# Another order of work in a recurrent prompt loop, and a last stage with four buffers

### What does this kernel compute?

```python
def step(S, inp):
    rt, wt, kt, vt, at, bt = inp
    sa = jnp.einsum('bhij,bhj->bhi', S, at)
    S = S * wt[:, :, None, :] + sa[..., None] * bt[:, :, None, :] + vt[..., None] * kt[:, :, None, :]
    return S, jnp.einsum('bhij,bhj->bhi', S, rt)
...
y = x * lax.rsqrt(jnp.mean(x * x, axis=-1, keepdims=True) + eps) * norm_out
```

### What was edited?

In `store_y` ScalarE only squares. VectorE does both factors in one scalar_tensor_tensor that reads PSUM and writes the output rows; it forms the mean of block i+1 ahead of the scaling of block i. PSUM and the output rows have four buffers.

In `rwkv_prompt` the same operations stand in another order in four streams:

```diff
 # store_y
+    BUF = 4
-        pt = ph.ps("pt", [P, 2, KD, P])
-        rows_sb = ph.sb("rows", [P, 2, D])
+        pt = ph.ps("pt", [P, BUF, KD * P])
+        rows_sb = ph.sb("rows", [P, BUF, D])
...
-                act.wait_ge(rooted, i + 1)
-                if i >= 2:
-                    act.wait_ge(out[i % 2], 16 * (i // 2))
-                act.activation(rows_sb[:rows, i % 2, :], pt[:rows, i % 2].rearrange("p k t -> p (k t)"),
-                               ACT.Copy, scale=rstd[:rows, i:i + 1]).then_inc(scaled, 1)
...
+                dve.scalar_tensor_tensor(rows_sb[:rows, i % BUF, :], pt[:rows, i % BUF], rstd[:rows, i:i + 1],
+                                         gb[:rows, :], ALU.mult, ALU.mult).then_inc(done, 1)
+            dve.wait_ge(gain_in, 16)
+            mean(0)
+            for i in range(N):
+                if i + 1 < N:
+                    mean(i + 1)
+                scale(i)
 # rwkv_prompt, TensorE
+                if old:
+                    first_rhs(t - 1)
                 if now:
                     product(t, 0)
-                if old:
-                    first_rhs(t - 1)
-                if new:
-                    turn_low(t + 2)
-                if now:
                     join(t, 0)
                 if gone:
                     turn_y(t - 2)
                 if new:
-                    lowrank(t + 2)
+                    turn_low(t + 2)
                 if old:
                     solve(t - 1)
+                if new:
+                    lowrank(t + 2)
                 if now:
                     product(t, 1)
 # ScalarE
+                if old:
+                    copy_u0(t - 1)
                 if now:
                     copy_product(t, 0)
-                if old:
-                    copy_u0(t - 1)
 # GpSimd
+                if now:
+                    level(t, 1)
                 if nxt:
                     level(t + 1, 0)
                 if new:
                     root_k(t + 2)
-                if nxt:
-                    level(t + 1, 1)
-                if new:
                     bonus(t + 2)
 # VectorE
-                if new:
-                    sum_k(t + 2)
                 if now:
                     add_join(t, 0)
                 if new:
+                    sum_k(t + 2)
                     add_rank(t + 2)
...
                 if old:
                     centre(t - 1)
-                    next_state(t - 1)
                 if now:
                     mask2(t, 0)
+                if old:
+                    next_state(t - 1)
+                if new:
+                    tilde(t + 2)
+                if now:
+                    mask2(t, 1)
+                    mask2(t, 2)
+                if old:
+                    variance(t - 1)
+                if now:
+                    add_join(t, 2)
                 if has(t + 3):
                     add_low(t + 3)
                 if new:
-                    tilde(t + 2)
-                if now:
-                    add_join(t, 2)
-                    mask2(t, 1)
-                    mask2(t, 2)
-                if new:
                     sum_bonus(t + 2)
-                if old:
-                    variance(t - 1)
                 if has(t + 3):
                     gate_low(t + 3)
```

More of the change, by code:

```diff
@@ L528, in store_y, with rows_of @@
         ss, ms, rstd = (ph.sb(n, [P, NT + 1]) for n in ("ss", "ms", "rstd"))
-        gain_in, turned, squared, meaned, rooted, scaled, done = (
-            ph.sem(n) for n in ("gain_in", "turned", "squared", "meaned", "rooted", "scaled", "done"))
-        out = [ph.sem(f"out{b}") for b in range(2)]
+        gain_in, turned, squared, meaned, rooted, done = (
+            ph.sem(n) for n in ("gain_in", "turned", "squared", "meaned", "rooted", "done"))
+        out = [ph.sem(f"out{b}") for b in range(BUF)]
         block = ph.block()
         N = NT + 1
+        def rows_of(i):
+            return P if i < NT else NS
         @block.sync
@@ L538, in _ @@
             for i in range(N):
-                rows = P if i < NT else NS
+                rows = rows_of(i)
                 sp.wait_ge(done, i + 1)
-                sp.dma_start(y[i * P:i * P + rows, :], rows_sb[:rows, i % 2, :]).then_inc(out[i % 2], 16)
-            sp.wait_ge(out[0], 16 * ((N + 1) // 2))
-            sp.wait_ge(out[1], 16 * (N // 2))
+                sp.dma_start(y[i * P:i * P + rows, :], rows_sb[:rows, i % BUF, :]).then_inc(out[i % BUF], 16)
+            for b in range(BUF):
+                sp.wait_ge(out[b], 16 * len(range(b, N, BUF)))
         @block.tensor
@@ L547, in _ @@
             for i in range(N):
-                rows = P if i < NT else NS
-                if i >= 2:
-                    pe.wait_ge(scaled, i - 1)
+                rows = rows_of(i)
+                if i >= BUF:
+                    pe.wait_ge(done, i - BUF + 1)
                 for k in range(KD):
-                    mm = pe.transpose(pt[:rows, i % 2, k, :], xT[:, k, i * P:i * P + rows], C["ident"][:])
+                    mm = pe.transpose(pt[:rows, i % BUF, k * P:(k + 1) * P], xT[:, k, i * P:i * P + rows], C["ident"][:])
                 mm.then_inc(turned, 1)
@@ L561, in _ @@
                     act.wait_ge(squared, i)
-                act.activation(junk[:rows, :], pt[:rows, i % 2].rearrange("p k t -> p (k t)"), ACT.Square,
-                               accum_out=ss[:rows, i:i + 1]).then_inc(squared, 1)
-                act.wait_ge(rooted, i + 1)
-                if i >= 2:
-                    act.wait_ge(out[i % 2], 16 * (i // 2))
-                act.activation(rows_sb[:rows, i % 2, :], pt[:rows, i % 2].rearrange("p k t -> p (k t)"),
-                               ACT.Copy, scale=rstd[:rows, i:i + 1]).then_inc(scaled, 1)
+                act.activation(junk[:rows, :], pt[:rows, i % BUF], ACT.Square, accum_out=ss[:rows, i:i + 1])\
+                    .then_inc(squared, 1)
         @block.gpsimd
@@ L579, in _, with mean @@
         def _(dve):
-            dve.wait_ge(gain_in, 16)
-            for i in range(N):
-                rows = P if i < NT else NS
+            def mean(i):
+                rows = rows_of(i)
                 dve.wait_ge(squared, i + 1)
@@ L585, in _, with scale @@
                                   ALU.add).then_inc(meaned, 1)
-                dve.wait_ge(scaled, i + 1)
-                dve.tensor_tensor(rows_sb[:rows, i % 2, :], rows_sb[:rows, i % 2, :], gb[:rows, :],
-                                  ALU.mult).then_inc(done, 1)
+            def scale(i):
+                rows = rows_of(i)
+                dve.wait_ge(rooted, i + 1)
+                if i >= BUF:
+                    dve.wait_ge(out[i % BUF], 16 * (i // BUF))
+                dve.scalar_tensor_tensor(rows_sb[:rows, i % BUF, :], pt[:rows, i % BUF], rstd[:rows, i:i + 1],
[6 more added lines that the diff above has]
+                scale(i)
 def project_rows(nc, name, xh, xl, rstd, w, cw, n, dst, kept):
@@ L3167, in _ @@
             for t in slots:
-                new, nxt, old = has(t + 2), has(t + 1), has(t - 1)
+                new, nxt, now, old = has(t + 2), has(t + 1), has(t), has(t - 1)
                 if has(t - 2):
                     root_y(t - 2)
+                if now:
+                    level(t, 1)
                 if nxt:
```

### Where does the old version spend its time?

How to read it: one execution, slowest core, us unless ns; L and a number is a source line. 1 busy time by engine, 2 the same in 40 slices (tenths; PEclk the granted TensorE clock), 3 DMA queues, 4 the chain that set the end, 5 groups by cost and what they waited for, 6 DMA issues and landing times. The chain is left out here.

```text
span 4208.0 us, 64508 instructions
## 1 busy us (share of the span) xinstructions
PE 3700.9 (88%) x23773; PEld 3511.9 (83%) x23773; DVE 2318.0 (55%) x4107; ACT 1034.3 (25%) x1911; POOL 1301.8 (31%) x1034
## 2 busy tenths in 40 slices
PE   8999488865778989999998899867877999999996
PEld 8999277753656889999998899757876999999996
DVE  3155677634553256656555665237864366555654
ACT  2000233215774221111111222014541111111113
POOL 4221333323213333333323233215543233232321
PEclk9999689966898999999999999878997999999998
DMA  5244311022007411011111122222332111111101
GB/s 182 78 150 144 106 46 45 8 64 75 17 11 260 148 42 61 30 54 35 55 35 31 52 89 86 83 69 67 86 77 76 40 51 55 35 50 40 50 30 52
DMA packets 372301, 290.81 MB, mean 69 GB/s; under 512 B 100815, under 2 KB 338703, under 8 KB 371781
## 3 DMA queue, kind: packets, MB, share of 16 engines
q1 hardware_dynamic: 322072, 214.51, 17.6%
q10 hardware_dynamic: 44940, 57.32, 4.0%
q0 software_dynamic: 5120, 16.78, 1.1%
HBM read 216.46 MB, written 74.06 MB: 69 GB/s over the span
## 5 line engine op out<-in xcount | busy, mean ns | idle before, releaser
L1037 PE MATMUL fup_acc<-ffn_high,w_wh 128*128 128x364 f32 (+1 forms) x2112 | 700.9, 332 | 19.7 <-DVE ffn_low L1157 15.0
L1038 PE MATMUL fup_acc<-ffn_low,w_wh 128*128 128x364 f32 (+1 forms) x2112 | 699.1, 331 | 0.0
L1039 PE MATMUL fup_acc<-ffn_high,w_wl 128*128 128x364 f32 (+1 forms) x2112 | 698.8, 331 | 0.0
L1213 DVE TENSOR_TENSOR trunk_xT<-fup_dn,trunk_xT 128x364 f32<-128x364 f32 x528 | 282.7, 535 | 256.7 <-PE fup_dn L1069 256.7
L1037 PEld LDWEIGHTS fup_acc<-ffn_high,w_wh 128*128 128x128 f32 x2112 | 401.3, 190 | 23.4 <-issue 9.4
L1038 PEld LDWEIGHTS fup_acc<-ffn_low,w_wh 128*128 128x128 f32 x2112 | 401.5, 190 | 0.0
L1039 PEld LDWEIGHTS fup_acc<-ffn_high,w_wl 128*128 128x128 f32 x2112 | 401.2, 190 | 0.0
L1067 PE MATMUL fup_dn<-fup_gh,fup_dh 128*128 128x364 f32 (+1 forms) x1056 | 346.8, 328 | 0.0
L1068 PE MATMUL fup_dn<-fup_gl,fup_dh 128*128 128x364 f32 (+1 forms) x1056 | 346.2, 328 | 0.0
L1069 PE MATMUL fup_dn<-fup_gh,fup_dl 128*128 128x364 f32 (+1 forms) x1056 | 345.8, 327 | 0.0
L354 PE MATMUL p_acc<-p_wh,even_in_high 128*128 128x296 f32 (+1 forms) x936 | 281.9, 301 | 9.0 <-DVE even_in_low L393 6.4
(11 more groups left out here) (778 smaller groups left out, 8626.9 us busy)
## 6 DMA issues: line engine op xcount, KB each, us to landing
w_ws<-in_ffn_w_up SPq DMA_DIRECT2D x88, 512.0 KB, 3.8
fup_ds<-in_ffn_w_down SPq DMA_DIRECT2D x22, 1024.0 KB, 5.7
fs_kp<-in_cache_fox_k SPq DMA_DIRECT2D x64, 256.0 KB, 5.4
fs_vp<-in_cache_fox_v POOLq DMA_DIRECT2D x64, 256.0 KB, 5.3
ev<-p_o ACTq DMA_DIRECT2D x104, 148.0 KB, 1.8
p_ws<-in_ev_w_in SPq DMA_DIRECT2D x12, 1184.0 KB, 6.8
qkv<-gqkv_conv ACTq DMA_DIRECT2D x24, 544.0 KB, 2.7
w_ws<-in_od_w_in SPq DMA_DIRECT2D x24, 512.0 KB, 4.1
```

The costliest lines, as they stand in the source:

```text
L1037: pe.matmul(ps, wh[:, b, k], xh[:, k, c0:c0 + w_], start=(k == 0), stop=False)
L1038: pe.matmul(ps, wh[:, b, k], xl[:, k, c0:c0 + w_], start=False, stop=False)
L1039: mm = pe.matmul(ps, wl[:, b, k], xh[:, k, c0:c0 + w_], start=False, stop=(k == KD - 1))
L1213: dve.tensor_tensor(xT[:, t, c0:c0 + w_], dn[m % 2][:, :w_], xT[:, t, c0:c0 + w_], ALU.add).then_inc(added, 1)
```

### How fast was the old version?

| what | value |
|---|---|
| median of three runs | 4213.0 us (4205.28 to 4213.45) |
| the profiled execution | 4209.58 us, span 4208.0 us |
| granted TensorE clock, mean | 0.918 |
| busy share of the span | PE 88%, DVE 55%, POOL 31%, ACT 25% |
| one slot of the RWKV prompt loop, first masked copy to the next (526.4 to 836.4 us, 7 slots) | 44.3 us |
| VectorE busy in those 310.0 us | 232.7 us recorded |
| last stage, first transposes to the end of the span | 4173.0 to 4208.0 us |
| scalar_tensor_tensor of 128x1024 on VectorE (L1201), mean | 1280 ns |

### What happened to the run time?

Change in run time: -0.87%.

The kernel after takes 4171.45 us (median of four runs, 4170.52 to 4173.87) against 4211.52 us of before (4205.28 to 4213.45): ratio 0.9913, 95% interval 0.9898 to 0.9927, so 40 us less. The profiled execution has a span of 4169.6 us.

The account below looks back on a forecast made before the run. The prediction took both changed stages to be bound by the order of small operations, not by any engine's work. It summed 4213 - 13 (last stage) - 16 (RWKV loop) = 4184 us, range 4166 to 4201 us.

Parts of the forecast that it names:

- The last stage, 13 us off: Last stage: the last scaling ends some 14 us earlier, stores stay behind it, so 13 us off.
- the two reasons with a size of their own: RWKV loop: second product starts about 2 us sooner; add_low and the third join, 1.2 us, fill the low-rows wait.
- The serial ring of mean, power, ScalarE's scaling and VectorE's gain: Last stage before: scalings of two blocks start 3.10 us apart, so nine blocks take about 28 us.
- the two bounds that the forecast took: Last stage after: VectorE about 1.4 us per block; TensorE's transposes about 10 us for the five remaining blocks.
- The loop, 16 us off: RWKV loop: reordered work in several streams saves 2 us per slot over eight slots, 16 us.
- solving ahead of the low-rank products lets this second product start about 2 us sooner: RWKV loop, TensorE: earlier second product shortens VectorE's wait for the sums of the decays, 14.5 us in seven slots.
- Add_low and the third join: RWKV loop, VectorE: this 1.2 us of work, formerly ahead of the long chain, fills the wait for ScalarE's low rows.
- the earlier root of the variance: RWKV loop: the root of the variance gets ready earlier; no size of its own given.
- The second level's masks leaving GpSimd's wait for TensorE: RWKV loop, GpSimd: these masks no longer stand behind a wait for TensorE; no size of its own given.
- The low-rank products coming later, which returns a part: RWKV loop, TensorE: low-rank products behind the solve come later and give back an unsized part of the gain.
- the rival case 3 us in each of eight slots: RWKV loop: late low-rank products delay VectorE's decays; with 12 us from the last stage, 4225 us; chance of slower 0.04.

### Why was the prediction right, and where its reasons were not?

The main cause of the 40 us is a pair of changes of like size: the last stage, and TensorE's solve standing ahead of the low-rank products in the RWKV loop. With the last stage changed alone the kernel took 4193.6 us instead of 4210.6; with all of the change but that one move it took 4185.9 us, with the move 4171.45 us. So the stage gives 17.0 us, the move 14.5 us and the rest of the new loop order 7.7 us, the last of which is not clear of noise by itself. The first and the third compare kernels that ran in one set beside the kernel before. The 4171.45 us came from an earlier set, in which the kernel before took 4211.5 us. The sum, 39.2 us, agrees with the 40 us of the direct comparison, and each part is good to a few us only. In the two traces the spans differ by 38.4 us: 14.6 us in the last stage, 18.2 us in the loop, and 4.1 us in the sample part of RWKV that nobody edited.

- **The time, 4184 us in 4166 to 4201 us:** right, and 12.5 us high. The loop was undersized by 6 us (16 forecast, 14.5 and 7.7 measured) and the last stage by 4 us; the rest is the time before (4211.5 us, not 4213) and noise. That the loop came as near as this is partly luck, since the two reasons with a size of their own (2 us and 1.2 us per slot) did not hold as given.
- **The last stage, 13 us off:** right in mechanism and nearly in size. By the traces it went from 35.0 to 20.1 us with this part alone, 14.9 us; by the medians it is 17.0 us. The serial ring of mean, power, ScalarE's scaling and VectorE's gain (3.10 us per block) became one VectorE operation of 1.27 us. Of the two bounds that the forecast took, VectorE's 1.4 us per block is what was measured (12.5 us for nine). TensorE's transposes ran at 1.1 to 1.45 us per block and held one block up by 0.8 us; a store held up another by 0.4 us.
- **The loop, 16 us off:** the step that failed is the reason for shortening VectorE's wait for the sums of the decays (two groups of matmuls that stand behind the second product of the inversion in TensorE's stream), and with it the size. The forecast said that solving ahead of the low-rank products lets this second product start about 2 us sooner, and so the sums behind it, as if the old order cost that in every slot. The move alone, in the old kernel, did let it start sooner (24.6 to 25.1 us into three slots, where it had been 26.3 and 26.5 us in the two quick slots of before). But in two of the five like slots (passes of the loop) of before VectorE did not wait for the sums at all. In the other three TensorE stood idle for 3.2 to 4.0 us until VectorE had added the first low-rank product, and then its granted clock fell (in one of them to 0.58 over the next 7.5 us, where it had been 1.00). The solve and the second product took 6.6 to 7.0 us there instead of 3.7 us, and VectorE waited 4.3 to 5.6 us each, 14.5 us together. Another trace of the same loop had the wait in all five slots, 22.7 us. The Trainium skill (page "TensorE: Matmul & The Clock Gate", part 1) says that the array's clock has two levels, that the lower one is the default and activity brings the upper one, and that the moment of the rise varies from run to run. The traces agree on the levels (the second product took 2.00 us at a granted clock of 1.00, which is 2.4 GHz, and 3.73 us at 0.50), and they show that the fall varies too, with three slots in one trace and five in another.
- **That the old order's wait comes from the clock:** with the old order kept and the idle time filled by three unused products, all five slots ran the solve and the second product in 3.7 us, the wait was gone, and the kernel took 4201.2 us instead of 4207.9. The move alone in the old kernel gave 4200.0 us instead of 4210.6, with three slots of 45.0 to 45.2 us, which is what the old order takes where its clock stays up (44.8 and 44.9 us). In the new order of the other streams the order counts as well: with all of the change but the move, VectorE waited 8.6 us for the sums, 4.3 us in the one slot whose clock fell and 4.3 us in four slots at full clock.
- **Add_low and the third join, two pieces of VectorE's work, filling its wait for ScalarE's low rows, 1.2 us per slot, and the earlier root of the variance:** right in direction, and the first too large. With VectorE's order alone the wait for the low rows went from 18.3 to 16.5 us, 0.4 us in each of five waits, and the one for the root of the variance from 3.5 to 1.6 us. The kernel took 4202.75 us instead of 4210.6; the ratio, 0.9989 (0.998 to 0.9999), puts the gain at 4.6 us, between 0.4 and 8.4 us.
- **The second level's masks leaving GpSimd's wait for TensorE (GpSimd masks the triangular matrix for each level of the inversion):** wrong as a gain of its own. In the loop before neither VectorE nor TensorE shows a wait for them, and with GpSimd's order alone the kernel took 4213.7 us against 4207.9. Beside the move they have a use that the forecast did not name: with the move alone the masks ran beside VectorE's two operations for the decays, which took 11.6 us in the loop instead of 4.2 us; with the whole change these take 4.2 us again.
- **The low-rank products coming later, which returns a part, and as the rival case 3 us in each of eight slots:** it returns 2.2 us in seven slots, VectorE's waits for the two products after the change (1.3 and 0.9 us). Of these, 1.95 us fell in the one slot whose clock dropped in the low-rank products. In the others VectorE was still busy with the substitution and a join when the products came, so almost nothing shows.

What stays open: how the 14.5 us that the move is worth in the new order, and the 10.6 us in the old, divide into clock and order. In the old order the move brings GpSimd's masks onto VectorE's decays, and in the new one four slots wait at full clock without it; both would make the move worth more in the new order, but no run separates them. Filling the idle time gave 6.8 us; there too VectorE's operations took 6.2 us longer in all. The number of slots in which the clock falls differs between traces: with TensorE's old order and no filler the loop took 307 to 320 us in four of them, and the medians carry some of that. TensorE's other moves (the first right-hand side and the first join earlier, the low rows turned later) and ScalarE's were never run by themselves.

### What carries over to other kernels?

Look at a TensorE idle time in a loop for what follows it: if the same matmuls take 3.7 us in one slot and 2.0 us in the next, compare the granted clock of those stretches. Here independent work moved into the gap kept the clock up for what followed in it. A wait that appears in some like slots and not in others is a sign that order alone does not explain it. A wait's sum is not what its removal is worth: 14.5 us of waiting were worth 9.0 us in the slots that had it, while VectorE's own operations took 6.5 us longer in the loop beside GpSimd's. In a short last stage with several engines in a ring, count the ring's period, then ask for the fewest hand-overs per block.

### What was not expected?

- The clock's fall differs between traces of one loop: three of five slots in one trace of the old loop, five in another, with idle times of 2.75 to 4.3 us before them. Idle times of 2.76 and 2.92 us were not followed by a fall in the trace of before, and ones of 2.75 and 2.76 us were in the other. Times of unedited phases moved with the granted clock as well: the sample part of RWKV took 73.2 to 77.3 us over the traces here, with 0.65 granted at 77.2 us, 0.68 at 77.3 us and 0.71 at 73.2 us.
- VectorE and GpSimd slow each other where they overlap. In the trace after, GpSimd's two masks for the first product run at 627.81 us for 4.00 us together (2.50 us in a slot of before), and two of VectorE's additions and products of 128x512 under them take 1.76 and 1.64 us, where they take 0.68 and 0.69 us in before. The same pair takes 1.76 and 1.64 us in four of the five slots after; in the first slot the masks ran later (542.36 us), and the second fence shows the first of the pair there:

```profile
627.81 4.00 POOL L3153 TENSOR_TENSOR rw_NL<-trunk_xT,rw_upper 128x512 f32<-128x512 f32 x2 [2.08 <-PE rw_PS L2851]
...
628.92 1.76 DVE L3213 TENSOR_TENSOR rw_vv<-rw_prv,rw_raw 128x512 f32<-128x512 f32 x1
630.72 1.64 DVE L3216 TENSOR_TENSOR rw_kk<-rw_cur,rwt_k_k 128x512 f32<-128x512 f32 x1
```

```profile
541.23 0.69 DVE L3213 TENSOR_TENSOR rw_vv<-rw_prv,rw_raw 128x512 f32<-128x512 f32 x1
```

  In before the same masks fell on two other VectorE operations (1.09 us for rw_low and 1.77 us for rw_y), so the change moved this cost and did not remove it.
